# The recurrence's depthwise convolution: five passes on VectorE in place of diagonal products on TensorE

### What is the reference?

```python
def centred_conv(x, w, b):
    T = x.shape[1]
    left = (CONV_WIDTH - 1) // 2
    right = CONV_WIDTH - 1 - left
    xp = jnp.pad(x, ((0, 0), (left, right), (0, 0)))
    y = b
    for j in range(CONV_WIDTH):
        y = y + xp[:, j:j + T] * w[j]
    return y
...
    u = centred_conv(x_lru, conv_w, conv_b)
    a_f, b_f = lru_coeffs(u, w_r[0], b_r[0], w_i[0], b_i[0], lru_lam[0])
    a_b, b_b = lru_coeffs(u, w_r[1], b_r[1], w_i[1], b_i[1], lru_lam[1])
    hf = linear_scan(a_f, b_f, h0_f, False)
    hb = linear_scan(a_b, b_b, h0_b, True)
    lru = (hf + hb).astype(x.dtype) * jax.nn.silu(g_lru)
    out = jnp.concatenate([att, lru], axis=-1) @ w_out
```

### Which lines change?

The fill kind `C`, the diagonal matrices `wD` and their evictions go. In their place VectorE reads the chunk `xl` (bf16) once for each tap: a multiply and add of the bias that writes `uf` in f32, and four multiply-adds that read `uf` and `xl` and write `uf`, each behind a wait for the pass before. The scheduler's constants are changed along with it: the places of `X` in the timetable, the start and stride of the recurrence, `AHEAD`, `ROOTS_RANK`, `SLACK`, `LAG` and `MOST`. The order of the steps on all engines follows from them.

```diff
@@ -53,13 +53,18 @@
 
 
 OUT_TILES = [16, 17, 18, 19] + list(range(16))
-PARTS = {"K": 8, "Q": 8, "X": 8, "LG": 8, "PK": 8, "PQ": 8, "V": 8, "G": 8, "PT": 8, "C": 5, "R": 1, "I": 1, "MT": 1, "CK": 1, "O": 16}
+PARTS = {"K": 8, "Q": 8, "X": 8, "LG": 8, "PK": 8, "PQ": 8, "V": 8, "G": 8, "PT": 8, "R": 1, "I": 1, "MT": 1, "CK": 1, "O": 16}
 SHORT = ("R", "I", "MT", "CK")
 ON_ACT = ("R", "I", "G", "LG", "O")
 X_ORDER = [7, 6, 5, 4, 3, 2, 1, 0, 8]
-LRU_FIRST = -10
-LRU_STRIDE = 118
-AHEAD = 30
+X_AT = -4.21
+X_PACE = 4.18
+X8_AT = 72.76
+CONV_US = 3.2
+CONV_RANK = 0.0
+LRU_FIRST = -16
+LRU_STRIDE = 117
+AHEAD = 33
 HASTE = 5
 
 
@@ -96,9 +101,8 @@
         for b in range(5):
             put((-28, 20, 46, 82, 116)[b] if h < NH - 1 else -20 + 3 * b, "G", b, (-31, 6, 13, 44, 80)[b] if h < NH - 1 else -24)
             put(pair_end(0, b) + 4, "MT", b, pair_end(0, b))
-        lru = [("X", 7, -4), ("X", 6, 0), ("C", 7, 4), ("X", 5, 6), ("C", 6, 10), ("X", 8, 66), ("C", 8, 92)]
-        lru += [("X", c, 11 + 5 * (4 - c)) for c in range(5)]
-        lru += [("C", c, 15 + 5 * (5 - c)) for c in range(6)]
+        lru = [("X", 8, X8_AT)]
+        lru += [("X", c, X_AT + X_PACE * (7 - c)) for c in range(8)]
         lru += [("LG", n, (74, 82, 88, 100, 112)[n]) for n in range(5)]
         for s in range(NDC):
             q = batch_of(s)
@@ -122,7 +126,7 @@
 EXP_US = 0.905
 ROOT_US = 0.53
 TABLES_US = 2.85
-ROOTS_RANK = 2
+ROOTS_RANK = 3.04
 LAST = NU * (NH - 1)
 END = NU * NH
 HT_USERS = ("K", "Q", "V", "PK", "PQ", "PT", "G", "X", "LG")
@@ -217,15 +221,13 @@
                 add("SP", ("mix_store", h, b), 0.4, [("out", "MT", h, b)], [(("stored", "mix", n), 3.0)], "mix")
 
     for j in range(NJ):
-        add("DVE", ("taps", j, 0), 0.8, [("written", "C", j - 1, 8) if j else None], [(("taps", j), 0.9)], "taps")
         for c in X_ORDER:
-            fill("X", j, c, [("load", "wx", j), ("written", "C", j - 1, 8 if c == 8 else 0) if j else None])
+            fill("X", j, c, [("load", "wx", j), ("conv", j - 1, 8 if c == 8 else 0) if j else None])
             add("DVE", ("X", j, c), 0.6, [("written", "X", j, c)], [(("out", "X", j, c), 0.75)], "X", -1)
             freed = ("iu", j, PIECE[0, 0]) if c == 8 else ("iu", j, PIECE[c + 4, 1]) if c < 4 else ("iu", j - 1, 13 if c == 4 else PIECE[c - 4, 0]) if j else None
             read = ("written", "I") + freed[1:] if freed else None
-            fill("C", j, c, [("out", "X", j, 8 if c == 8 else max(c - 1, 0)), ("taps", j), freed, read])
-            add("DVE", ("C", j, c), 0.65, [("written", "C", j, c), freed], [(("out", "C", j, c), 0.8)], "C", -1)
-            add("POOL", ("ub", j, c), 1.0, [("out", "C", j, c), read], [(("ub", j, c), 1.15)], "ub", -1)
+            add("DVE", ("conv", j, c), CONV_US, [("out", "X", j, 8 if c == 8 else max(c - 1, 0)), freed], [(("conv", j, c), CONV_US + 0.15)], "conv", CONV_RANK)
+            add("POOL", ("ub", j, c), 1.0, [("conv", j, c), read], [(("ub", j, c), 1.15)], "ub", -1)
         for s in range(NDC):
             k = NDC * j + s
             c, d = DC[s]
@@ -235,7 +237,7 @@
             add("ACT", ("R", j, s), 0.57, [("written", "R", j, s), old], [(("out", "R", j, s), 0.75)], "R", -0.5)
             add("ACT", ("I", j, s), 0.57, [("written", "I", j, s)], [(("out", "I", j, s), 0.75)], "R", -0.5)
             add("ACT", ("decay", j, s), 0.71, [("out", "R", j, s)], [(("ex", k), 0.9)], "decay", 0.5)
-            add("DVE", ("gated", j, s), 0.6, [("out", "I", j, s), ("out", "C", j, c)], [(("iu", j, s), 0.75)], "gated")
+            add("DVE", ("gated", j, s), 0.6, [("out", "I", j, s), ("conv", j, c)], [(("iu", j, s), 0.75)], "gated")
             add("POOL", ("square", j, s), 1.0, [("ex", k), ("im", k - NSET) if k >= NSET else None], [(("M", k), 1.15)], "square")
             if s == BATCHES[batch_of(s)][-1]:
                 q = batch_of(s)
@@ -460,9 +462,9 @@
     return plan, turn, order, ropes, max(clock.values())
 
 
-SLACK = 0.35
-LAG = 12
-MOST = 3
+SLACK = 0.41
+LAG = 13
+MOST = 5
 PLAN, TURN, FILLS, ROPES, PLANNED_US = plan_all()
 DONE = {f: k + 1 for k, f in enumerate(FILLS)}
 RIDX = {f: r for r, f in enumerate(ROPES)}
@@ -976,7 +977,7 @@
                 e.tensor_tensor(rs_j, vr_j, nhalf, ALU.pow).then_inc(s_p_rs, 1)
 
             def chunk_bf16(j, c):
-                read_out(e, "C", j, c)
+                e.wait_ge(s_cv, 5 * (9 * j + C_ORDER.index(c)) + 5)
                 if c == 8:
                     written(e, "I", j, PIECE[0, 0])
                 elif c < 4:
@@ -1173,22 +1174,6 @@
                     x = e.transpose(out=fbank(*f).bitcast(BF16)[:, ii * 128:(ii + 1) * 128], in_=att_b[:, ii, :], identity=ident)
                 x.then_inc(s_pe_fill, 1)
 
-            def lru_conv(f, first, last):
-                kind, j, c = f
-                if first == 0:
-                    read_out(e, "X", j, 8 if c == 8 else max(c - 1, 0))
-                    e.wait_ge(s_v_wD, j + 1)
-                if c < 8:
-                    for tp in range(first, last):
-                        x = mm(fbank(*f), wD[:, tp, :], xl[:, c * 512 + tp:c * 512 + tp + 512], tp == 0, tp == 4)
-                else:
-                    for m in range(2 * first, 2 * last):
-                        s, tp = divmod(m, 5)
-                        x = mm(fbank(*f)[:, s * 256:(s + 1) * 256], wD[:, tp, :], xl[:, 4100 + s * 260 + tp:4100 + s * 260 + tp + 256],
-                               m == 0, tp == 4, True)
-                if last == 5:
-                    x.then_inc(s_pe_fill, 1)
-
             def lru_gate(f, which):
                 kind, j, s = f
                 c, d = DC[s]
@@ -1234,8 +1219,6 @@
                 elif kind == "LG":
                     e.wait_ge(s_d_wgl, 16 * (h + 1))
                     project(f, wgl, G_ORDER[n], first, last)
-                elif kind == "C":
-                    lru_conv(f, first, last)
                 elif kind == "R":
                     e.wait_ge(s_d_wt, 16 * (h + 1))
                     lru_gate(f, 0)
@@ -1528,18 +1511,11 @@
                     e.wait_ge(s_d_mix, 16 * n)
                 e.tensor_copy(mix7[b % 2] if h == NH - 1 else mixo, fbank(*f).bitcast(BF16)[:, 0:512]).then_inc(evac(*f), 1)
 
-            def taps(j):
-                if j > 0:
-                    written(e, "C", j - 1, 8)
-                for tp in range(5):
-                    x = e.tensor_scalar(wD[:, tp, :], ident, lvec[:, j, tp:tp + 1], None, ALU.mult)
-                x.then_inc(s_v_wD, 1)
-
             def take_x(j, c):
                 f = ("X", j, c)
                 written(e, "X", j, c)
                 if j > 0:
-                    written(e, "C", j - 1, 8 if c == 8 else 0)
+                    e.wait_ge(s_cv, 5 * (9 * (j - 1) + C_ORDER.index(8 if c == 8 else 0)) + 5)
                 if j == 0 and c == 7:
                     e.wait_ge(s_p_xl0, 1)
                 if c < 8:
@@ -1548,21 +1524,36 @@
                     e.tensor_copy(xl[:, 4100:4620].rearrange("p (a b) -> p a b", a=2)[:, :, 2:258],
                                   fbank(*f).rearrange("p (a b) -> p a b", a=2)).then_inc(evac(*f), 1)
 
-            def take_conv(j, c):
-                f = ("C", j, c)
-                written(e, "C", j, c)
+            def conv(j, c):
+                n = 5 * (9 * j + C_ORDER.index(c))
+                read_out(e, "X", j, 8 if c == 8 else max(c - 1, 0))
                 if c == 8:
                     e.wait_ge(s_v_iu, NDC * j + PIECE[0, 0] + 1)
                 elif c < 4:
                     e.wait_ge(s_v_iu, NDC * j + PIECE[c + 4, 1] + 1)
                 elif j > 0:
                     e.wait_ge(s_v_iu, NDC * (j - 1) + (13 if c == 4 else PIECE[c - 4, 0]) + 1)
-                e.tensor_scalar(uf[uslot(c)], fbank(*f), lvec[:, j, 5:6], None, ALU.add).then_inc(evac(*f), 1)
+                if j == 0 and c in (7, 8):
+                    e.wait_ge(s_p_xl0, 1)
+                if j > 0 and c == 7:
+                    e.wait_ge(s_p_ub, 9 * j)
+                out = uf[uslot(c)].rearrange("p (a b) -> p a b", a=2)
+                for tp in range(5):
+                    if c < 8:
+                        x = xl[:, c * 512 + tp:c * 512 + tp + 512].rearrange("p (a b) -> p a b", a=2)
+                    else:
+                        x = xl[:, 4100:4620].rearrange("p (a b) -> p a b", a=2)[:, :, tp:tp + 256]
+                    if tp == 0:
+                        e.tensor_scalar(out, x, lvec[:, j, 0:1], lvec[:, j, 5:6], ALU.mult, ALU.add).then_inc(s_cv, 1)
+                    else:
+                        e.wait_ge(s_cv, n + tp)
+                        e.scalar_tensor_tensor(out, x, lvec[:, j, tp:tp + 1], out, ALU.mult, ALU.add).then_inc(s_cv, 1)
 
             def gated_input(j, s):
                 c, d = DC[s]
                 k = NDC * j + s
                 read_out(e, "I", j, s)
+                e.wait_ge(s_cv, 5 * (9 * j + C_ORDER.index(c)) + 5)
```

(9 more changed lines are left out.)

### What did one profiled run look like?

One profiled execution on the slowest core, in us unless ns is written; L12 is line 12 of the kernel. 1 busy time (PEld: TensorE's weight loads), 2 busy tenths in 40 slices (PEclk: granted clock), 3 DMA queues, 4 the chain that ended last, 5 costly groups with the idle time before them and its releaser, 6 DMA issues.

```text
span 2268.8 us, 60425 instructions; the slowest of 8 cores (2259.0 to 2268.8 us)
## 1 busy us (share of the span) xinstructions
PE 2001.2 (88%) x21520; PEld 1316.3 (58%) x21520; DVE 1211.3 (53%) x2264; ACT 1633.0 (72%) x1990; POOL 596.9 (26%) x603
## 2 busy tenths in 40 slices
PE   5547998999898989889989988998998998999998
PEld 5535755565555656566556655665655665766653
DVE  0263557476646744683574575476646643442233
ACT  1270498877889588877887698859889587667741
POOL 1101233233323221331242233223223221212234
PEclk9758999999999999999999999999999999999999
DMA  6861302222112220122122111122101225141343
GB/s 183 193 220 60 95 23 46 41 47 58 45 29 30 73 51 13 34 63 52 27 43 50 53 37 45 26 78 43 39 18 34 65 50 97 46 164 64 103 146 130
DMA packets 104156, 153.85 MB, mean 68 GB/s; under 512 B 39360, under 2 KB 76224, under 8 KB 103616
## 3 DMA queue, kind: packets, MB, share of 16 engines
q1 hardware_dynamic: 55616, 117.49, 16.1%
q0 software_dynamic: 48256, 32.51, 9.5%
HBM read 144.32 MB, written 25.58 MB: 75 GB/s over the span
## 4 chain that ended last, share of the span: by engine, by line
PE 59%; issue 12%; DVE 12%; ACT 11%; DMA 3%; POOL 1%; DVEq 1%; ACTq 0%; SPq 0%; POOLq 0%
PE ps_f L1061 28%; PE ps_av L1061 19%; PE ps_s L1061 12%; ACT Et L1257 5%; DVE I L1574 1%; ACT xn L1271 1%; DVE att_b L1518 1%; ACT A L1257 1%; ACT L1257 1%; DMA wa<-w_ada 1%; DVE osq L1505 1%; ACT M L1257 1%; DMA xt<-xs 1%; DVE avs L1478 1%; DVE rt L1426 1%
## 5 line engine op out<-in xcount | busy, mean ns | idle before, releaser
L1257 ACT ACTIVATE Et<-ps_s 128x1024 bf16<-128x1024 f32 x1168 | 1152.4, 1029 | 381.0 <-PE ps_s L1061 265.8
L1061 PE MATMUL ps_av<-vh,Et 128*128 128x129 bf16 x9216 | 712.1, 221 | 45.8 <-ACT Et L1257 39.2
L1061 PEld LDWEIGHTS ps_av<-vh,Et 128*128 128x128 bf16 x9216 | 558.8, 98 | 291.6 <-issue 234.2
L1061 PE MATMUL ps_s<-qT,kT 64*128 64x256 bf16 x4608 | 370.4, 274 | 12.4 <-ACT Et L1257 11.0
L1061 PEld LDWEIGHTS ps_s<-qT,kT 64*128 64x128 bf16 x4608 | 170.8, 94 | 162.8 <-issue 114.0
L1061 PE MATMUL ps_f<-hT,wq 128*128 128x512 bf16 x896 | 231.9, 383 | 10.1 <-DVE mixo L1529 2.0
L993 POOL TENSOR_TENSOR M<-A 128x512 f32<-128x512 f32 x112 | 130.5, 1166 | 280.3 <-ACT A L1257 280.1
L1061 PE MATMUL ps_f<-wq,hT 128*128 128x128 bf16 (+1 forms) x2304 | 166.9, 226 | 12.2 <-DVE vh L1437 6.1
L1061 PE MATMUL ps_f<-hT,wx 128*128 128x512 bf16 x576 | 162.3, 379 | 6.8 <-DVE xl L1546 2.5
L1257 ACT ACT_TABLE_LOAD x84 | 107.8, 1283 | 74.9 <-PE ps_s L1061 54.8
L1061 PEld LDWEIGHTS ps_f<-wq,hT 128*128 128x128 bf16 x2304 | 142.7, 98 | 28.6 <-issue 19.4
(11 more groups left out here) (136 smaller groups left out, 2472.6 us busy)
## 6 DMA issues: line engine op xcount, KB each, us to landing
tab<-rope SPq DMA_DIRECT2D x96, 512.0 KB, 3.9
xt<-xs SPq DMA_DIRECT2D x32, 512.0 KB, 4.9
wa<-w_ada POOLq DMA_DIRECT2D x12, 1024.0 KB, 7.5
xr<-xs SPq DMA_DIRECT2D x16, 512.0 KB, 4.7
y_s<-yt SPq DMA_DIRECT2D x16, 512.0 KB, 3.0
wq<-w_qkv POOLq DMA_DIRECT2D x8, 768.0 KB, 9.6
mix_d<-lru_b SPq DMA_DIRECT2D x40, 128.0 KB, 1.7
mt<-mix_d SPq DMA_DIRECT2D x5, 1024.0 KB, 9.3
```

The source lines that it names most:

```text
L1061: return e.matmul(out, lhsT=lhsT, rhs=rhs, start=start, stop=stop, skip_group_check=skip)
L1257: return e.activation(out=out, in_=in_, func=func, scale=scale, bias=bias)
```

### What were the times without the change?

| | before |
|---|---|
| time, median of 3 runs | 2335.65 us (2269.83 to 2344.14) |
| time of the profiled execution | 2270.38 us |
| span of the profiled core | 2268.8 us |
| TensorE busy | 2001.2 us (88%) |
| ScalarE busy | 1633.0 us (72%) |
| VectorE busy | 1211.3 us (53%) |
| GpSimd busy | 596.9 us (26%) |
| spans of the 8 cores | 2259.0 to 2268.8 us |
| mean granted TensorE clock of the cores | 0.965 to 0.990 |

### What did the forecast say?

TensorE was taken to set the pace in the long middle. Of 78 us saved there, 47 us reach the end, less 12 us for late evictions: 35 us off 2270 us, so 2235 us, range 2195 to 2305 us.

### What happened to the run time?

Slower: a run takes 1.4% more time than it did.

| | before | after |
|---|---|---|
| time, median | 2302.74 us (4 runs, 2268.8 to 2344.14) | 2302.31 us (4 runs, 2300.99 to 2304.12) |
| ratio to the kernel before | 1 | 1.0136, 95% interval 1.0124 to 1.0148 |
| time of the profiled execution | 2270.38 us | 2302.85 us |
| span of the profiled core | 2268.8 us | 2301.3 us |
| TensorE busy | 2001.2 us | 1976.9 us |

Two executions of the kernel before ran longer because the clock of one die was lower (2335.65 and 2344.14 us); the ratio leaves such executions out, here and in the experiments, and so the equal medians don't contradict it. The change made the kernel 1.36% slower, 31 us on 2270 us (2270 x 0.0136).

A forecast was written before the change was run, and what follows sets the result against it.

The forecast's parts named there:

- What bounds the kernel: Between 300 and 2268 us TensorE was said to set the pace, busy for 1796 of 1968 us (91%).
- The saving, 47 us of 78 us: 360 diagonal products taken off TensorE were worth 78 us; about 60%, 47 us, was expected to reach the end.
- 12 us for evictions that come late behind a convolution: On VectorE, a convolution can hold back an eviction that TensorE or ScalarE waits for; some 12 us lost.
- The summed load: VectorE gains 72 convolutions of 3.45 us, 248 us in all, 180 us net of the dropped evictions and diagonal matrices.
- no new bound: VectorE would be busy for some 1276 of 1968 us, so it would not set the pace.
- The way to a slower kernel: VectorE's fixed order: convolutions keeping TensorE from a fill bank for 2 us each add 144 us, giving 2336 us.

### Why was the prediction wrong?

The kernel became 31 us slower, 1.36%, where 35 us faster was forecast. **The main cause: the 288 multiply-adds on VectorE cost 69 us.** With these multiply-adds left out and nothing else changed, the kernel took 0.9833 of the time before; with them it takes 1.0136. Together with the first pass they stand in VectorE's fixed order as blocks of 4.27 us, planned with 3.2 us, that no eviction and no attention step can pass.

The measured 2303 us lie just inside the stated range, which ended at 2305 us. That is no merit of the mechanism: the kernel moved the other way.

- **What bounds the kernel.** The prediction took TensorE to set the pace, at 91% busy. With four of each convolution's five products left out of the kernel before, its order unchanged, 62 us at 0.217 us each, the kernel gained only about 10 us, by a single value. TensorE's idle time rose by 38 us, of which 24 us were waits for ScalarE's exponentials; part of this the prediction had said.
- **The saving, 47 us of 78 us.** With the multiply-adds left out, the changed kernel came 38 us below the kernel before. The term was 9 us too large. The 38 us hold more than the products: the newly planned order, the convolution's turns in the fill banks and a lighter VectorE. In the old order, with the turns kept, only 10 us of 62 us were to be had. Which of these made the difference is not shown.
- **The step that failed: 12 us for evictions that come late behind a convolution.** It measured 69 us. The summed load was about right: VectorE's busy time rose by 213 us where 180 us were forecast (a first pass 0.61 us and a multiply-add 0.81 us, for 0.45 and 0.75 us). From that sum the prediction concluded that VectorE would be no new bound, which is an average over the span. In 22 of the 60 stretches of 25 us between 300 and 1800 us VectorE is busy for 21 us or more, against 5 of them before the change. TensorE's waits for the attention's results, the value banks' copy, the rotations, the gates and V rose from 56 to 118 us. The 38 us gained and the 69 us lost, both read from the kernel without the multiply-adds, make the measured 31 us.
- **What it left out: the clock.** Behind such waits TensorE's clock was found at the lower of its two levels: four products took 1.86 us after a wait of 2.32 us, and five took 1.25 us a little later. TensorE spent 119.6 us at half clock in place of 50.8 us, which took back an estimated 29 us of its saving.
- **The way to a slower kernel** was named rightly in VectorE's fixed order. The fill bank that stays full is about half of it: of the 62 us by which these five waits rose, 29 us are at fill banks, and the rest is at the value banks and for the attention's results. Its size, 2 us for each of 72 convolutions, was too large: TensorE's idle time rose by 71 us, about 1 us for each.

The new timetable is not the cause. With the old constants and the convolution still on VectorE the kernel took 1.0204 of the time before. Nor is the amount of work on VectorE the whole cause. With the convolution planned at 3.9 us the ratio was 1.0059, and TensorE's waits for those five steps of VectorE, 118 us after the change, came to 80 us. With its five passes planned as steps that others may pass it was 0.9926, faster than before by 17 us; these waits stayed at 78 us, and the time at half clock fell from 106.9 to 80.3 us. So fewer late evictions went with the right length; by what way the five steps gain is open. By these two orders, 17 us of the 69 us go with the wrong length and 30 us with the undivided block. The remaining 21 us (2270 x (0.9926 - 0.9833)) lie between two kernels with different orders and are no price of the passes by themselves. How much of this division is chance of the particular orders was not tried.

### What carries over to other kernels?

In a kernel where each engine goes through a fixed order, a moved piece of work costs what it delays at its place. The busy share of the engine that takes it over says little: four passes for each convolution cost 244 us in an order that hadn't planned them and 69 us as undivided blocks in one that had planned them too short, and the same five passes planned one by one made the kernel 17 us faster than before the change. So plan the new steps at the length that a trace shows, waits between them included, and try dividing long ones. Look at busy time in short stretches, and count the clock that the extra gaps cost TensorE.

### What did the runs show of the hardware?

The multiply-add with a bf16 and an f32 source takes 0.81 us on average, where a planned convolution of 3.2 us leaves 0.64 us for each of its five passes, and the trace shows two reasons. The tile's own view after the change (duration ns min/median/max):

```profile
L1550 DVE SCALAR_TENSOR_TENSOR uf<-xl,lvec,uf x288: 750/752/1575, 266.9 to 1764.1; 128x512 f32<-128x512 bf16 x144
L1557 DVE SCALAR_TENSOR_TENSOR I<-I,uf x112: 659/686/1751, 276.6 to 1810.7; 128x512 f32<-128x512 f32 x112
```

By itself it takes 0.75 us, more than the 0.69 us of the same operation on two f32 tiles. And the 45 of 288 that overlap with a GpSimd instruction on the profiled core take 1.12 us on average, against 0.75 us for the other 243. The Trainium skill, "SBUF — State Buffer", section "SBUF: two separate sides", describes a pair of SBUF ports that a VectorE instruction with two inputs in SBUF shares with a GpSimd instruction that reads SBUF: whichever starts first holds it for its whole instruction, and the other is blocked meanwhile. The two averages and the longest pass of 1.58 us agree with it.
